# Fox attention with the gate projection spread over the heads: one half-slab piece of it inside each head, summed gates made once, 128-row query passes

**Profile.** The page is one execution under the profiler, slowest core; times in us unless marked ns, Lnnn a source line. Parts: engine busy times, 40 slices in busy tenths (PEclk is TensorE's granted clock), DMA queues, the critical chain, the costliest instruction groups (busy, mean ns, idle before and its releaser), DMA issues.

```text
span 4162.3 us, 80383 instructions
## 1 busy us (share of the span) xinstructions
PE 4026.0 (97%) x27816; PEld 3588.2 (86%) x27816; DVE 2930.1 (70%) x5273; ACT 1798.5 (43%) x2579; POOL 199.7 (5%) x212
## 2 busy tenths in 40 slices
PE   8999999999989999999997999999999999999999
PEld 7789999888769999888775999988878799998887
DVE  5259877875467977885558697788655269778865
ACT  4344434445434443445443444444444244434444
POOL 2000000000330000000223000000001000000000
PEclk9599999999999999999999999999999699999999
DMA  6045555555525555555541555455555145555555
GB/s 199 19 147 177 167 166 167 171 183 194 169 71 172 176 163 167 171 172 192 176 137 41 169 176 163 165 171 171 190 178 162 36 161 176 164 166 167 174 188 167
DMA packets 180301, 659.57 MB, mean 158 GB/s; under 512 B 20039, under 2 KB 20039, under 8 KB 179680
## 3 DMA queue, kind: packets, MB, share of 16 engines
q1 hardware_dynamic: 179552, 653.87, 48.1%
q0 software_dynamic: 640, 4.29, 0.3%
HBM read 657.03 MB, written 1.05 MB: 158 GB/s over the span
## 4 chain that ended last, share of the span: by engine, by line
PE 90%; DVE 5%; issue 3%; POOL 1%; ACT 1%; POOLq 0%; DVEq 0%; ACTq 0%
PE ps L1175 28%; PE ps L1177 27%; PE ps L1176 27%; PE ps L1449 3%; DVE lo L670 1%; PE ps L1318 1%; PE ps L1310 1%; PE ps L1438 1%; DVE big L900 1%; PE ps L1315 1%; PE ps L1332 0%; PE ps L1312 0%; POOL lo L361 0%; PE ps L1220 0%; PE ps L1345 0%
## 5 line engine op out<-in xcount | busy, mean ns | idle before, releaser
L670 DVE TENSOR_TENSOR lo<-raw,hi 128x1024 fp32r<-128x1024 f32 x1227 | 1503.3, 1226 | 918.5 <-PE ps L1177 906.0
L446 ACT CAST hi<-raw 128x1024 fp32r<-128x1024 f32 x1243 | 1274.5, 1051 | 937.4 <-PE ps L1177 825.2
L1175 PE MATMUL ps<-xhi,hi 128*128 128x256 f32 x4632 | 1331.0, 287 | 9.2 <-DVE lo L670 6.3
L1176 PE MATMUL ps<-xlo,hi 128*128 128x256 f32 x4632 | 1316.1, 284 | 0.0
L1177 PE MATMUL ps<-xhi,lo 128*128 128x256 f32 x4632 | 1315.4, 284 | 0.0
L1175 PE MATMUL ps<-hi,xhi 128*128 128x512 f32 x2656 | 1052.1, 396 | 21.0 <-DVE xlo L1024 13.2
L1177 PE MATMUL ps<-hi,xlo 128*128 128x512 f32 x2656 | 1036.9, 390 | 0.0
L1176 PE MATMUL ps<-lo,xhi 128*128 128x512 f32 x2656 | 1035.5, 390 | 0.0
L1175 PEld LDWEIGHTS ps<-xhi,hi 128*128 128x128 f32 x4632 | 894.9, 193 | 15.6 <-DVE lo L670 10.0
L1176 PEld LDWEIGHTS ps<-xlo,hi 128*128 128x128 f32 x4632 | 895.1, 193 | 0.0
L1177 PEld LDWEIGHTS ps<-xhi,lo 128*128 128x128 f32 x4632 | 894.3, 193 | 0.0
(11 more groups left out here) (201 smaller groups left out, 2352.6 us busy)
## 6 DMA issues: line engine op xcount, KB each, us to landing
raw<-in_stream SPq DMA_DIRECT2D x1243, 512.0 KB, 3.3
big<-in_sk POOLq DMA_DIRECT2D x4, 1024.0 KB, 7.4
resid<-in_x SPq DMA_DIRECT2D x2, 512.0 KB, 3.8
out<-resid SPq DMA_DIRECT2D x1, 1024.0 KB, 4.0
prm<-in_prm POOLq DMA_DIRECT2D x1, 59.0 KB, 5.5
big<-in_wup POOLq DMA_DIRECT2D x1, 34.0 KB, 5.1
```

Of the source, the lines that this page charges most:

```text
L446: nc.scalar.copy(hi[:, base % HI, :], raw[:, k, :]).then_inc(s_hi, 1)
L670: nc.vector.tensor_tensor(lo[:, base % LO, :], raw[:, base % RAW, :], hi[:, base % HI, :], ALU.subtract).then_inc(s_lo, 1)
L1175: nc.tensor.matmul(out_, lh, rh, start=start, stop=False)
L1176: nc.tensor.matmul(out_, lh, rl, start=False, stop=False)
```

**Timings so far.**

- Median of 3 runs: 4162.26 us (4161.79 to 4163.96)
- The profiled execution: own time: 4164.08 us
- The profiled execution: span: 4162.3 us
- PE busy: 4026.0 us, 97%
- DVE busy: 2930.1 us, 70%
- ACT busy: 1798.5 us, 43%
- POOL busy: 199.7 us, 5%
- Mean granted TensorE clock: 0.969
- DMA: 659.57 MB, mean 158 GB/s

**Computes.**

```python
def fox_mixer(x, w_in, b_f, q_gain, k_gain, w_out):
    proj = x @ w_in                         # q, k, v, g: 1024 columns each; f: 16
    q = rms_norm(to_heads(q, 16), q_gain)   # 16 heads of 64
    k = rms_norm(to_heads(k, 16), k_gain)
    log_f = log_sigmoid(f + b_f)
    # logit[t,s] = q.k/8 + c[t] - c[s], c = cumsum(log_f), s <= t ; softmax ; @ v
    o = forgetting_attention(q, k, to_heads(v, 16), log_f)
    o = o * sigmoid(to_heads(g, 16))
    return from_heads(o) @ w_out
```

**Patch.** It touches the Fox layers only.

- The gate group (the last eight of the 32 slabs) is no longer run before the heads. SP loads it in another cut: each buffer holds two 128-row chunks of 512 columns (`load_half_columns`), so each slab is two pieces of six matmuls (`gate_piece`: one chunk, both token tiles, 512 columns). Pieces 0 and 1 run before the first head's logits, piece h+2 inside head h, the last in head 13. Their sums build up in banks 6 and 7; after piece 7 and after piece 15 DVE takes them out.
- The sigmoid becomes an exponential on ACT (L613 of the new file), and on DVE plus one (L880), reciprocal (L885) of 1024 elements a row, and a product with the heads' output (L893); the last two heads are multiplied one by one.
- The forget gates are summed once (three fp32 matmuls after slab 14, `ct`), and each head adds them with two matmuls instead of six. The mask of both tiles is one matmul.
- Q is transposed after slab 18, and ACT writes it to `QP`, one 128-row block per head with the other head's 64 rows zero. The query by key matmuls have 128 rows.
- The norms of q and k come earlier in the slab loop. PE transposes the first six chunks of the result in two parts, around the last product with V.

```diff
+SPLIT_GATES = [L["in"] + GATE_AT for L in PLAN.layers if L["kind"] == "fox"]
...
-        nur = sb("nur", [P, 2 * P], F32R)
+        nur = sb("nur", [P, P])
+        esel = sb("esel", [P, FOX_HEADS], F32R)
+        ct = sb("ct", [P, SEQ], F32R)
...
+            def load_half_columns(n0):
+                for j in range(DC):
+                    n, nh, c = n0 + j, j // 4, 2 * (j % 4)
+                    sp.wait_ge(s_lo, n - RAW + 1)
+                    sp.dma_start(raw[:, n % RAW, :].rearrange("p (c w) -> p c w", c=2),
+                                 stream[n0 + c:n0 + c + 2, :, nh * 512:(nh + 1) * 512].rearrange("c p w -> p c w")
+                                 ).then_inc(s_raw[n % RAW], 16)
...
-                    norm_power(QR[:, 32:64], QS[:, 32:64])
+                    norm_power(QR[:, 32:48], QS[:, 32:48])
+                    norm_power(QR[:, 48:64], QS[:, 48:64])
...
+            def queries(L, b):
+                f = L["fox"]
+                act.wait_ge(s_tq, 2 * L["tq"] + 1 + b)
+                act.wait_ge(s_qg, f + 1)
+                for side in range(2):
+                    ins = nc.scalar.activation(QP[:, 4 * b + side:4 * b + side + 3:2, :],
+                                               ps[:, b, :].rearrange("p (c t) -> p c t", t=SEQ), ACT.Copy,
+                                               scale=QGM[:, side:side + 1])
+                ins.then_inc(s_tqa, 1)
...
+                    if h % 2 == 0 and h < FOX_HEADS:
+                        n = L["in"] + GATE_AT + 3 + h // 2
+                        round_slab(n, n)
+                    if h in (7, 14):
+                        half = h // 14
+                        act.wait_ge(s_fg, 4 * f + 2 * half + 2)
+                        v = PR[:, :, 3 * D + half * 512:3 * D + (half + 1) * 512]
+                        nc.scalar.activation(v, v, ACT.Exp, scale=-1.0).then_inc(s_fe, 1)
...
+                if k in (16, 17):
+                    scale(0, k - 16, ab["qk"])
+                if k in (18, 20):
+                    square(1, (k - 18) // 2)
+                if k in (19, 21):
+                    tt = (k - 19) // 2
+                    head_sums(1, tt)
+                    means(32 + 16 * tt, 48 + 16 * tt)
+                if k in (22, 23):
+                    scale(1, k - 22, ab["qk"] - 1 + k - 22)
...
+                def gate_out_of_psum(half):
+                    dve.wait_ge(s_used, gate_slab + 4 * (half + 1))
+                    for tt in range(TT):
+                        nc.vector.tensor_scalar(sig(half)[:, tt, :], ps[:, 6 + tt, :], -87.0, None,
+                                                ALU.max).then_inc(s_fg, 1)
+                def one_plus(half):
+                    dve.wait_ge(s_fe, 2 * f + half + 1)
+                    mark(nc.vector.tensor_scalar(sig(half), sig(half), 1.0, None, ALU.add))
+                def inverse(half):
+                    join()
+                    mark(nc.vector.reciprocal(sig(half), sig(half)))
+                def gate_heads(h0, h1):
+                    join()
+                    dve.wait_ge(s_o, b0 + h1)
+                    a, n = h0 * FOX_DH, h1 * FOX_DH
+                    g = PR[:, :, 3 * D + a:3 * D + n]
+                    nc.vector.tensor_tensor(g, PR[:, :, a:n], g, ALU.mult).then_inc(s_fm, 1)
+                def head_out(g):
+                    dve.wait_ge(s_pv, b0 + g + 1)
+                    join()
+                    o = ps[:, 4 + g % 2, 0:P].rearrange("p (t d) -> p t d", t=TT)
+                    if g < FOX_HEADS - 2:
+                        ins = nc.vector.tensor_tensor(PR[:, :, g * FOX_DH:(g + 1) * FOX_DH], o,
+                                                      RL[:, g, :].unsqueeze(2).broadcast_to([P, TT, FOX_DH]), ALU.mult)
+                        ins.then_inc(s_o, 1)
+                        return
+                    for tt in range(TT):
+                        gate = PR[:, tt, 3 * D + g * FOX_DH:3 * D + (g + 1) * FOX_DH]
+                        ins = nc.vector.scalar_tensor_tensor(out=gate, in0=o[:, tt, :], scalar=RL[:, g, tt:tt + 1],
+                                                             in1=gate, op0=ALU.mult, op1=ALU.mult)
+                    ins.then_inc(s_o, 1)
...
+                    if h in (6, 14):
+                        gate_out_of_psum(h // 14)
+                    if h in (8, 15):
+                        one_plus(h // 15)
+                    if h in (9, 16):
+                        inverse(h // 16)
+                    if h == 10:
+                        gate_heads(0, 8)
+                    if h == 16:
+                        gate_heads(8, 14)
                     if h >= 2:
...
+                        head_out(h - 2)
+                    if h % 2 == 0 and h < 14 or h == 15:
+                        n = gate_slab + 2 + (h + 1) // 2 - (h == 15)
+                        split_slab(n, n)
...
+            def fox_early(L, k):
+                f = L["fox"]
...
+                if k == 14:
+                    pe.wait_ge(s_lfc, f + 1)
+                    first, second = ps[:, 5, 0:P], ps[:, 5, P:2 * P]
+                    nc.tensor.matmul(first, LFD[:, 0, :], nur[:], start=True, stop=True)
+                    nc.tensor.matmul(second, LFD[:, 0, :], nur[:, P - 1:P].broadcast_to([P, P]), start=True, stop=False)
+                    nc.tensor.matmul(second, LFD[:, 1, :], nur[:], start=False, stop=True).then_inc(s_ctp, 1)
+                if k == 18:
+                    pe.wait_ge(s_ev, L["ev"] + 8)
+                    pe.wait_ge(s_qk, 4 * f + 2)
+                    chunks_transposed(L, range(4))
...
+                chunks_transposed(L, range(4, 8), 4)
+                def gate_piece(p):
+                    j, q = divmod(p, 2)
+                    n, half, c = gate_slab + j, j // 4, 2 * (j % 4) + q
+                    if q == 0:
+                        pe.wait_ge(s_lo, n + 1)
+                    w = slice(q * 512, (q + 1) * 512)
+                    for tt in range(TT):
+                        t = slice(tt * P, (tt + 1) * P)
+                        if p == 0 and tt == 0:
+                            pe.wait_ge(s_ev, L["ev"] + 10)
+                        if p == 8:
+                            pe.wait_ge(s_fg, 4 * f + tt + 1)
+                        ins = product(ps[:, 6 + tt, :], xhi[:, c, t], xlo[:, c, t],
+                                      hi[:, n % HI, w], lo[:, n % LO, w], c == 0, c == DC - 1)
+                    if q == 1:
+                        ins.then_inc(s_used, 1)
 
                 def logits(h):
-
-
 
                     if h >= 2:
                         pe.wait_ge(s_exp, b0 + h - 1)
...
-
...
+                    c, b = h // 2, h % 2
+                    s0, s1 = ps[:, b, 0:P], ps[:, b, P:3 * P]
+                    sel = esel[:, h:h + 1].broadcast_to([P, P])
+                    diagonal = ps[:, b, :].rearrange("p (a x) -> p a x", a=2)[:, :, 0:P]
+                    nc.tensor.matmul(s0, QP[:, h, 0:P], TR[:, 8 + c, 0:P], start=True, stop=False)
+                    nc.tensor.matmul(s1, QP[:, h, P:2 * P], TR[:, 8 + c, :], start=False, stop=False)
+                    nc.tensor.matmul(s0, sel, ct[:, 0:P], start=False, stop=False)
+                    nc.tensor.matmul(s1, sel, ct[:], start=False, stop=False)
+                    nc.tensor.matmul(diagonal, identb[:], maskb[:].unsqueeze(1).broadcast_to([P, 2, P]),
+                                     start=False, stop=True).then_inc(s_s, 1)
+                gate_piece(0)
+                gate_piece(1)
                 logits(0)
                 for h in range(FOX_HEADS + 1):
                     if h + 1 < FOX_HEADS:
                         logits(h + 1)
+                    if h + 2 < PIECES:
+                        gate_piece(h + 2)
                     if h < FOX_HEADS:
                         pe.wait_ge(s_exp, b0 + h + 1)
+                        if h < 2:
+                            pe.wait_ge(s_tqd, L["tq"] + 3 + h)
                         if h >= 2:
                             pe.wait_ge(s_pte, b0 + h - 1)
                         for b in range(3):
                             ins = nc.tensor.transpose(ps[:, 2 + h % 2, b * P:(b + 1) * P],
                                                       PB[:, h % 2, b * P:(b + 1) * P], ident[:])
                         ins.then_inc(s_pt, 1)
+                    if h == FOX_HEADS:
+                        pe.wait_ge(s_fm, 2 * f + 1)
+                        transposed(range(4), lambda tt: PR[:, tt, 3 * D:4 * D])
                     if h >= 1:
                         g = h - 1
+                        if g == 0:
+                            pe.wait_ge(s_ev, L["ev"] + 12)
                         pe.wait_ge(s_pte, b0 + g + 1)
                         if g >= 2:
                             pe.wait_ge(s_o, b0 + g - 1)
@@ -1343,7 +1527,8 @@
                         nc.tensor.matmul(o[:, 0:FOX_DH], pt(0), v(0), start=True, stop=True)
```

(62 more changed lines are left out.)

164 lines of the change are left out of this document (84 added, 80 removed).

**Estimate beforehand.** PE was taken to bound the head stage, at half clock. Entry and heads 63.6, stall 1.9, tail 16.3, moved work 3.3 make 85.1 us a layer, 68.7 us gained over two layers: 4094 us, range 4073 to 4125.

**Outcome.** New time over old: 0.9769, so faster.

The changed kernel takes 4066.22 us (median of 4 runs, 4065.82 to 4067.64) against 4162.44 us (4161.79 to 4163.96) before: a ratio of 0.9769, 95% interval 0.9752 to 0.9786. The profiled execution's span went from 4162.3 to 4064.1 us, 98.2 us less. I had forecast 4094 and a range of 4073 to 4125.

A forecast was written before the change was run, and what follows sets the result against it.

The forecast's parts named there:

- The clock: PE in the heads: full clock instead of 0.51, because of the fuller entry and the dense third of each head.
- Part 1: Each head: 4.15 us at full clock against 5.61 now; 0.51 removed, 1.36 added by the piece, 1.15 transposes and V.
- Part 3: Long reciprocal on DVE in head 9: 8.5 us for 1024 elements, stalling PE 1.9 us before head 10.
- Rival C: The 1024-element reciprocal runs at the rate of other operations, 1.22 us; 9.2 us less a layer, 4075 us; chance 0.08.
- Part 4: Tail, from the end of head 13's pass to the first row step: 16.3 us, PE idle some 7 of them.
- Parts 2 and 5: Entry after slab 23: transposes 1.91, two pieces 2.72, logits(0) 1.64 us; work moved into the slab loop: 3.3 us.
- rival D: DVE falls behind in slabs 12 to 23: 13 us more a layer, 4121 us; chance 0.06.
- The sum: Per layer 63.6 + 1.9 + 16.3 + 3.3 = 85.1 us; gains 34.0 and 34.7, together 68.7 us.
- Rivals A and B: A: half clock throughout heads, 4186 us, chance 0.08; B: clock falls at head 10's stall and stays down, 4125 us, 0.16.
- The main case: Full clock in the heads, 4080 to 4112 us, its width a head 0.2 us less or 0.5 more than 4.15; chance 0.62.

The follow-up runs named there:

- b_fill: The kernel before with 18 dense matmuls of 128x512 put into its entry per Fox layer, results unread: 4087.82 us, ratio 0.9823.
- a_pf: The changed kernel with all sixteen gate pieces ahead of the heads, none inside them: 4093.09 us, ratio 0.9831.
- a_group: The changed kernel with the gate projection back as a group ahead of the heads, its sigmoid on ACT, no long reciprocals: 4046.61 us, ratio 0.9724.
- a_gap: The changed kernel with two extra reciprocals of 1024 elements a row on DVE in head 3, on unread keys: 4086.11 us (single run).
- a_group_gap: a_group with two extra reciprocals of 1024 elements a row on DVE in head 4, on unread keys: 4077.06 us (single run).
- a_pf_rows64: The changed kernel with all sixteen gate pieces ahead of the heads and 64-row query by key matmuls: 4107.6 us, ratio 0.9868.

**Why the prediction missed.**

**The clock: right outcome, half-wrong reason.** I took the full clock for the new heads, and it is there. I argued it from two things. The entry (two empty us less, dense pieces) is enough, even for the old heads, as b_fill shows. The other, "a third of each head is then the kind of matmul at which the clock rose", is not needed: a_pf and a_group have no such third. What I had not seen is that the new heads may need no good entry either: after gaps of 8 and 12 us (a_gap, a_group_gap) they are back at 1.00 within about one head. The piece is not what does it, since a_group_gap has none; the rows have a part in it, since a_pf comes back after its gap and a_pf_rows64, which differs from it in the rows alone, does not. No run puts the old entry in front of the new heads. The inference "64-row passes, 64-column products and transposes keep it occupied without counting for enough" was too strong. Those heads do hold 1.00 if they enter at it; no run shows them climb back. The same 100% of busy share stood at 0.51 for 88 us in the old kernel and at 1.00 for 45 us in b_fill.

**Part 1, the head: the step that failed.** "Going from 64 to 128 rows adds no columns, so I cost it at nothing in time" was wrong. The four switches between 64 and 128 rows in a head cost 0.67 us, and the change removes them. The 0.51 us for gate matmuls and masks was right. Transposes and V are 0.94 us against 1.15. They had no row at full clock before the change; b_fill has them at 1.05 (127.07 to 128.12), with the switch into the next logits in it, and that switch was already in my 2.15, which ran up to the next logits. For the same reason the ratio 3.66 / 2.15 compared unequal stretches: 3.66 ended at the transposes. The piece inside a head is 1.47, not 1.36. A head is 3.39 us against 4.15, so thirteen heads (0.76 each) and head 0 (0.67) make 10.6 us a layer.

**Part 3, the long reciprocal: right kind, wrong slope.** I drew a line through 154 ns at 2 elements and 203 at 8, 8.2 ns an element. The sizes 128, 320 and 1024 give (6553 - 942) / 896 = 6.26 ns: 6.55 us against 8.5. The stall in front of head 10 is 1.33 us, not 1.9; the shorter reciprocal and the shorter heads work against each other there. Rival C (the rate of other operations, 1.22 us) is out.

**Part 4, the tail:** 143.00 to 156.23, 13.2 us against 16.3, of which 2.0 are the reciprocal. PE idles 6.3 us where I said some 7, and the clock of 0.50 behind it is as forecast.

**Parts 2 and 5:** entry 93.55 - 89.07 + 1.0 = 5.5 us up to the end of logits(0) against 6.3. What moved into the slab loop costs (89.07 - 20.76) - (87.06 - 21.76) = 3.0 us from the first slab of the q group to the end of slab 23, where 3.3 was said; DVE kept up, so rival D did not happen.

**The sum:** 67.2 + 3.0 = 70.2 us a layer against 85.1 forecast. The head gives 10.6 of the 14.9 missed, the tail 3.1, the rest is entry, stall and moved work. Rivals A and B both needed heads that cannot lift the clock, and these heads can. My range took its lower end from rival C on top of a head of 4.15 us (4073, where C's own sum gives 4075). The main case's width for the head, 0.2 us less, had no row behind it, and over 28 heads it is 5.6 us, which gives 4088 and not the 4080 that I wrote. The chances do not add up either: all cases but A make 0.92, where I wrote 0.90 for faster. The head was the largest term, thirteen times in each of two layers, and the rows that I took it from could not tell the price of the switches from that of the columns.

**What to carry to other kernels.**

Where PE is busy and the granted clock is at half, first look at what stood ahead of the stretch: the same instructions may run at either level, depending on how they were entered, and a dozen matmuls that compute nothing useful in the entry are a cheap test of it; here twelve gave 72 us (a single run) and eighteen 75, of the 96 of the whole change. Keep the number of rows of neighbouring matmuls the same, even if half of them are zeros; here the head with four switches cost 16 us more in the whole (4082.60 against 4066.22). And before work is spread to hide a gap, try to close the gap: here the spread brought long DVE operations, and the version without it is 19.6 us faster.

**What the hardware showed that I had not expected.**

- The same fully busy work lasts at either level of the clock: the old 64-row heads at 1.00 for 45 us (b_fill), the same heads at 0.51 for 88 us. After a gap 128-row heads return to 1.00 within about one head (a slow one of 3.6 us in a_pf); 64-row heads stay at 0.50 through 13.1 us in which PE is busy without a break (a_pf_rows64).
- A switch between 64 and 128 rows costs about 0.17 us on average (0.67 us for four); at it the weight load starts with its matmul instead of up to 0.11 us before it.
- A reciprocal on DVE: 0.94, 2.14 and 6.55 us for 128, 320 and 1024 elements a row, 6.26 ns an element, where a product of 1024 takes 1.22 us.
